# One reduction and four small copies of VectorE moved ahead of two expert steps in a hybrid decoder step

## The edit

The wait for `tokens_rdy` 2, the reduction into `same_row`, the four copies into `cwq` and their signal stand ahead of VectorE's steps 1 and 2 and not behind them.

```diff
             picks_of(0)
             picks_of(1).then_inc(picks_rdy, 1)
-            tile_step(1, 1)
-            tile_step(2, 0)
             dve.wait_ge(tokens_rdy, 2)
             V.tensor_reduce(same_row, ident[:, :].rearrange("p (q r) -> p r q", q=4), AX.X, ALU.add)
             for q in range(4):
                 ins = V.tensor_copy(cwq[32 * q:32 * q + NS], cw[0:NS, :, 4])
             ins.then_inc(picks_rdy, 1)
+            tile_step(1, 1)
+            tile_step(2, 0)
             with dve.Fori(1, NE // 2 - 2) as i:
                 tile_step(i * 2 + 1, 1)
                 tile_step(i * 2 + 2, 0)
```

## The program it belongs to

```python
def _moe(h, p):
    t = h.reshape(n * l, d)                                # 520 tokens, d = 1024
    ...                                                    # gi: best of 4 groups; wi, wv: best 2 of its 8 experts
    combine = jnp.einsum('tk,tke->te', wv, jax.nn.one_hot(eidx, N_EXPERTS, dtype=f32))
    out = jnp.zeros_like(t)
    for e in range(N_EXPERTS):                             # 32
        a = t @ p['w_gate'][e]                             # 1024 x 512
        u = t @ p['w_up'][e]
        out = out + combine[:, e:e + 1] * ((jax.nn.silu(a) * u) @ p['w_down'][e])
    return out

def _layer(x, h0_re, h0_im, p):
    ...
    x = x + mix @ p['w_out']
    x = x + _moe(_rmsnorm(x, p['norm2_g']), p)
# and a last _rmsnorm of x
```

## The kernel as it stood

| | before |
|---|---|
| median of 3 runs (lowest to highest) | 728.83 us (727.93 to 848.29) |
| the profiled execution, its span | 728.83 us, 727.1 us |
| mean granted TensorE clock | 0.984 |
| TensorE busy, VectorE, ScalarE, GpSimd | 652.3 us (90%), 255.7 (35%), 158.4 (22%), 97.2 (13%) |
| gating `gated_by` (L1184), mean of one | 755 ns |
| memory read in the span | 235.76 MB |

### Its profile

How to read it: one execution, slowest core, us unless ns; L and a number is a source line. 1 busy time by engine, 2 the same in 40 slices (tenths; PEclk the granted TensorE clock), 3 DMA queues, 4 the chain that set the end, 5 groups by cost and what they waited for, 6 DMA issues and landing times.

```text
span 727.1 us, 9232 instructions
## 1 busy us (share of the span) xinstructions
PE 652.3 (90%) x3176; PEld 314.2 (43%) x3176; DVE 255.7 (35%) x553; ACT 158.4 (22%) x312; POOL 97.2 (13%) x165
## 2 busy tenths in 40 slices
PE   8999999999999999996899999987777778778994
PEld 5478888874456533332233333322222222223331
DVE  7798997188265612111010101110001100001047
ACT  3677511132322111110011111101001010001123
POOL 5100000000000311222012121212211112121000
PEclk9999999999999899998999999999999999999999
DMA  9532005569848699999999999999999999999993
GB/s 326 222 116 112 5 1 189 184 240 431 300 150 313 208 427 423 425 422 422 428 424 426 424 424 422 425 422 428 422 426 426 426 424 425 425 425 423 411 351 127
DMA packets 32692, 244.48 MB, mean 336 GB/s; under 512 B 7344, under 2 KB 8016, under 8 KB 19584
## 3 DMA queue, kind: packets, MB, share of 16 engines
q1 hardware_dynamic: 25592, 233.95, 78.3%
q0 software_dynamic: 5280, 8.24, 3.1%
q10 hardware_dynamic: 1768, 1.53, 0.7%
HBM read 235.76 MB, written 17.09 MB: 348 GB/s over the span
## 4 chain that ended last, share of the span: by engine, by line
PE 65%; DVE 11%; DMA 11%; another core or an unknown queue 4%; ACT 3%; issue 3%; SPq 1%; ACTq 0%; POOLq 0%; POOL 0%; DVEq 0%
PE psA L1480 33%; PE psB L1480 30%; DMA mem<-in_w_gu 7%; DVE mem L785 4%; DMA mem<-y_d 2%; DVE mem L1009 1%; DMA mem<-x_d,mem 1%; PE psB L1485 1%; ACT front_c L709 1%; DMA y_d<-mem 1%; PE psA L1485 1%; ACT mem L717 1%; DVE mem L924 1%; DVE mem L936 1%
## 5 line engine op out<-in xcount | busy, mean ns | idle before, releaser
L1480 PE MATMUL psA<-mem 128*128 128x260 f32 (+8 forms) x848 | 200.9, 476 | 7.8 <-DMA mem<-in_w_down 5.4
L1480 PE MATMUL psB<-mem 128*64 128x512 f32 (+6 forms) x710 | 153.5, 490 | 13.6 <-DMA mem<-in_w_down 4.7
L1480 PEld LDWEIGHTS psA<-mem 128*128 128x128 f32 (+4 forms) x848 | 108.0, 161 | 82.2 <-issue 61.4
L1480 PE MATMUL psB<-mem,front_c 128*64 128x512 f32 (+3 forms) x554 | 121.5, 577 | 15.9 <-DMA mem<-in_w_gu 15.9
L1480 PE MATMUL psA<-mem,front_c 128*64 128x512 f32 (+2 forms) x548 | 121.1, 581 | 15.5 <-DMA mem<-in_w_gu 13.5
L1480 PEld LDWEIGHTS psB<-mem 128*64 128x64 f32 (+3 forms) x710 | 73.7, 160 | 78.1 <-issue 57.3
L1480 PEld LDWEIGHTS psB<-mem,front_c 128*64 128x64 f32 (+2 forms) x554 | 41.2, 142 | 94.5 <-issue 67.8
L1480 PEld LDWEIGHTS psA<-mem,front_c 128*64 128x64 f32 (+1 forms) x548 | 40.6, 142 | 93.0 <-issue 69.5
L1184 DVE SCALAR_TENSOR_TENSOR front_c<-psA,tiny,front_c 64x512 f32<-64x512 f32 x16 | 12.1, 755 | 180.7 <-ACT front_c L709 168.0
L785 DVE TENSOR_TENSOR mem<-mem 128x512 f32<-128x512 f32 (+15 forms) x109 | 65.5, 615 | 23.8 <-ACT mem L616 19.6
L1184 DVE SCALAR_TENSOR_TENSOR front_c<-psB,tiny,front_c 64x512 f32<-64x512 f32 x16 | 12.1, 755 | 173.3 <-ACT front_c L709 166.6
(11 more groups left out here) (260 smaller groups left out, 381.6 us busy)
## 6 DMA issues: line engine op xcount, KB each, us to landing
mem<-in_w_gu SPq DMA_DIRECT2D x61, 2048.0 KB, 35.2
mem<-in_w_down SPq DMA_DIRECT2D x30, 2048.0 KB, 37.5
mem<-in_w_out SPq DMA_DIRECT2D x2, 2048.0 KB, 8.4
y_d<-mem SPq DMA_DIRECT2D x1, 4096.0 KB, 11.8
mem<-y_d SPq DMA_DIRECT2D x8, 512.0 KB, 8.4
mem<-in_w_gu SPq DMA_DIRECT2D x6, 512.0 KB, 3.9
mem<-in_w_down SPq DMA_DIRECT2D x3, 1024.0 KB, 6.2
mem<-in_w_gu SPq DMA_DIRECT2D x3, 1024.0 KB, 7.1
```

Source lines behind the costliest of these rows:

```text
L1480: return nc.tensor.matmul(out, lhsT, rhs, start=start, stop=stop, skip_group_check=True)
```

## Expected

The late expert stage was taken to follow the weight stream, not TensorE. Of 6 to 7 us of TensorE delay, 1 us was to be lost: 728.8 + 1 = 729.8 us, range 727.5 to 734.5.

## On the chip

The kernel now needs 0.63% more time.

The changed kernel takes 732.92 us median (732.28 to 733.65, 5 runs) beside 728.09 us for the kernel before on the same chip: ratio 1.0063, interval 1.0051 to 1.0077, so 0.5 to 0.8% slower (one outlying run of the kernel before, 848.29 us, is left out of the ratio). That is inside the range given, and no move by 2%; but the loss is 4.8 us where 1 was forecast and 0 to 3 were called likely.

A forecast was written before the change was run, and what follows sets the result against it.

The forecast's parts named there:

- the wait, and that it happens once: VectorE, expert stage: reaches GpSimd's second token-counter signal near 258.3, stands until 267.78; a delay, no deadlock, once.
- TensorE's lateness does not reach the end as such: Expert stage: of TensorE's 6 to 7 us, little reaches the end; the weight stream only loses what it runs dry.
- the stop: TensorE before tile 2's gate and up products: waits for the turned copy, ending near 270.5; stands some 5.7 us.
- the first one: VectorE after GpSimd's signal: the moved reduction and four tiny copies, 0.95 us, run before the gating of tile 1.
- the clock: TensorE after its idle time: a lower granted clock, as after a longer earlier stop, adds about 1 us.
- The row that the 1 us went by: Profile row: a longer earlier stop, TensorE busy 5.10 of 10 us, then a granted clock of 0.72 for 10 us.
- I take 1 us lost: Weight stream: the load of 268.53 is issued near 274.5 to 275.5, just as the queue empties; 0 to 3 likely.
- The pessimistic case: Weight ring drains in the stall; the stream loses all of it plus the clock's cost: 736.8 us, still within 2%.

## Looking back

### Why the prediction was right in kind and short in size

**The cause.** The change makes VectorE wait for GpSimd in the first tiles of the expert stage. TensorE starts tile 2 late and at half clock, and the weight load that hangs on it is issued 8.8 us late. The weight stream, which sets the pace of all that follows, dries out: it lacks 3.7 us between 264 and 280 us of the trace, beside 3.9 us in the span and 4.8 us in the medians (728.09 to 732.92). With GpSimd's signal given earlier and all else as changed, the kernel took 728.90 us beside 728.34 for before. With the wait alone moved, and the work left where it was, it took 733.47 us.

**Right: the wait, and that it happens once.** The forecast was that GpSimd signals behind the scatter of tile 0, at 267.78 us, and that VectorE comes to the wait at 258.3. The trace has VectorE idle for 9.56 us, only one such stop, and the signal at 266.58. The expert stage stands 1.2 us earlier in this trace than in that of the kernel before; with these 1.2 us added, in before's time, the signal comes at 267.78.

**Right: that TensorE's lateness does not reach the end as such.** The forecast was that little of it does, as the stream loses only what it runs dry. The load came 8.8 us late and the kernel lost 4.8. A stop of TensorE of 8.73 us was put near 380 us by 47 extra reductions on VectorE; weight loads issued in 375 to 390 us of the kernel before took over 20 us to land. It made a load 10.3 us late and moved the time by 0.02% (interval -0.07 to +0.11%).

**Short: the stop.** It was forecast as 0.95 us of moved work plus gating and two copies behind the signal, which makes the turned copy end near 270.5 (the terms themselves add up to 270.34), and 5.7 us of stop. Measured in before's time, tile 2 started at 271.5 instead of 264.89, 6.6 us. The wrong term is the first one: between the signal and the gating lie 1.5 us in any case, with the moved work (1.55) or without it (1.50), and the work disappears under them. About 0.5 us lies between the end of the turned copy and TensorE's start, which the sum had at about 0.1.

**Short: the clock.** About 1 us was put in for it. TensorE stood idle from 263.86 us; its granted clock read 1.00 until 266 and 0.50 from 268, that is 1.2 instead of 2.4 GHz. Tile 2's products took 9.18 us instead of 7.04: 2.1 us. The row that the 1 us went by has TensorE at a mean granted clock of 0.72 for 10 us, of which it was busy for 9.14; an estimate from that row is (1 - 0.72) x 10 = 2.8 us, so the row itself asked for more. The Trainium skill's page "TensorE: Matmul & The Clock Gate" (section "Part 1: The HAM clock gate") has these two levels for the clock gate and nothing between, the lower one for an idle TensorE; by it a fall while TensorE waits is to be expected. The trace agrees: its windows read 0.50, and the mixed ones lie between. With TensorE kept busy through the stop by 29 matmuls of no use, its clock stayed at 1.00 and the kernel took 729.89 us: 0.27% over the kernel before instead of 0.63%, 2.6 us less.

**The term that was too small: "I take 1 us lost".** The prediction had the late load issued near 274.5 to 275.5, just as the queue empties, and took 1 us for that. The queue was judged well: its last load was issued at 263.9 and it lasted until about 274 in the changed kernel's trace, 275.2 in before's time. Two things were missing.

The first is that the load came at 277.3 in before's time, because of the two short terms above, so about 2.0 us of the stream was lost before the issue. The second is that a dry queue does not start again at an edge. With the load issued, the windows from 276 to 278 and from 278 to 280 moved only 115 and 369 GB/s, where the kernel before moves 424: another 1.7 us. The same start cost 1.6 us where TensorE was kept busy and 1.6 where the wait alone was moved. 2.0 and 1.7 make the 3.7 us that the stream lacks.

The kernel with TensorE kept busy is nearly the case that the prediction had in mind: its load was issued at 274.19, 275.4 in before's time. It still lost 2.0 us by its ratio and 2.4 us by its stream. So even the forecast moment was worth about 2 us, not 1, and the lateness beyond it made the rest.

The page "DMA: Bandwidth & Descriptors" of the Trainium skill (section "Specifications") has a first-byte latency of about 0.6 us for a load from SyncE's queue. In this trace the load is issued at 276.09 and the first slice with traffic begins at 276.75 and ends at 277.2, so between 0.7 and 1.1 us passed. The rest of the 1.7 us is a ramp.

**Luck in the range.** The range ended at 734.5 us and so holds the 732.92 measured. But the mechanism was priced at 1 us, with 0 to 3 likely, and 4.8 came: the range was right by its width and not by the sum.

**The pessimistic case** (736.8 us: stop and clock passed on in full, 5.7 + 2.3 = 8.0 us) had the lateness nearly right, 8.8 us. It was too high because 6.8 us of that passed while the queue still had transfers.

### What to carry to other kernels

Where a stream sets the pace and another engine frees its buffers, price a stop of that engine as the full lateness of the next load: the stop, with the waiting engine's own instructions after the signal in it, and the cost of the clock behind it. Take off the time for which transfers are still queued when that load is due, and if the stream runs dry, add its start. Here that is 8.8 - 6.8 + 1.7 = 3.7 us of the stream in the trace (4.8 us in the medians); 10.3 us late against a deep queue cost nothing. The difference is small beside its terms, so an error of 1 us in any of them counts in full once the stream is dry. And before a wait is moved ahead, look up when its signal is given; here the work behind the wait was not the cost, and giving the signal earlier made the same order free (728.90 us beside 728.34).

### What the runs showed of the hardware

With only the wait moved, VectorE took 1.50 us from the release of the wait to the first operation of its next step (267.85 to 269.35 us); the step begins with two register loads from memory on chip and a branch. In the changed kernel 0.95 us of small operations lay in that time (266.62 to 267.57), and it was 1.55 us. Behind the 47 extra reductions, which ended at 386.37, it was 1.81 us.

A queue of 2 MB loads that had run dry lost 1.6 to 1.7 us of its full rate of 424 GB/s behind the issue of the next load, in three kernels.

The price of the clock's fall differed, and not by the length of the stop: 32 products of 7.04 us took 9.18 and 9.88 us at the same program point behind stops of 6.44 and 6.40 us, and 8.49 us at another behind 8.73 us.
